# Softmax denominators of the self-attention: which adds run on VectorE, which on TensorE, and when the partition sum runs

**Trace summary.** The page is one execution under the profiler, slowest core; times in us unless marked ns, Lnnn a source line. Parts: engine busy times, 40 slices in busy tenths (PEclk is TensorE's granted clock), DMA queues, the critical chain, the costliest instruction groups (busy, mean ns, idle before and its releaser), DMA issues.

```text
span 2619.5 us, 33703 instructions; the slowest of 8 cores (2605.6 to 2619.5 us)
## 1 busy us (share of the span) xinstructions
PE 2446.6 (93%) x11621; PEld 1057.0 (40%) x11852; DVE 1204.4 (46%) x1756; ACT 956.4 (37%) x1243; POOL 51.0 (2%) x100
## 2 busy tenths in 40 slices
PE   5999989999999996679999998999999999999998
PEld 2444433333333332234444443444444444444443
DVE  2666688999898865742222221342112212211121
ACT  3666468988888854341111111211001001100100
POOL 1000000000000000000000000000000000000000
PEclk9999999999999998889999999999999999999999
DMA  9999240000000041314435348415343433433442
GB/s 185 187 183 184 57 91 9 25 20 22 25 17 1 1 97 33 65 33 82 79 65 93 69 73 178 100 37 97 77 85 65 88 73 66 95 65 74 88 97 97
DMA packets 27431, 201.40 MB, mean 77 GB/s; under 512 B 2944, under 2 KB 3200, under 8 KB 15104
## 3 DMA queue, kind: packets, MB, share of 16 engines
q0 software_dynamic: 13824, 153.26, 32.0%
q1 hardware_dynamic: 13440, 45.97, 5.3%
HBM read 344.09 MB, written 8.39 MB: 135 GB/s over the span
## 4 chain that ended last, share of the span: by engine, by line
PE 77%; DVE 11%; issue 5%; ACT 4%; DMA 2%; DVEq 0%; POOL 0%; ACTq 0%; SPq 0%; POOLq 0%
PE psum L288 75%; DVE arena L305 8%; ACT arena L302 3%; DVE arena L326 1%; DMA arena<-xT_own 1%; DMA arena<-xT_all 1%; ACT L302 1%; PE psum L439 1%; DVE arena L329 1%; PE psum L766 1%; PE psum L292 0%; DVE arena L322 0%; DVEq L156 0%; DVE arena L335 0%; POOL arena L285 0%
## 5 line engine op out<-in xcount | busy, mean ns | idle before, releaser
L288 PE MATMUL psum<-arena 128*128 128x512 bf16 (+2 forms) x10493 | 2386.3, 381 | 136.9 <-DVE arena L305 49.5
L288 PEld LDWEIGHTS psum<-arena 128*128 128x128 bf16 (+1 forms) x10724 | 1025.9, 100 | 1455.2 <-issue 347.1
L302 ACT ACTIVATE arena<-psum 128x1024 bf16<-128x1024 f32 (+2 forms) x806 | 673.2, 869 | 1246.4 <-PE psum L288 1189.7
L305 DVE TENSOR_TENSOR arena<-arena 128x1024 f32<-128x1024 f32 (+5 forms) x974 | 724.6, 744 | 451.0 <-ACT arena L302 354.6
L305 DVE TENSOR_TENSOR arena<-arena,psum 128x512 f32<-128x512 f32 x304 | 208.9, 688 | 794.4 <-PE psum L288 736.9
L302 ACT ACTIVATE arena<-arena 128x512 f32<-128x512 f32 (+7 forms) x186 | 162.3, 887 | 170.5 <-DVE arena L305 68.6
L302 ACT ACTIVATE arena<-psum,arena 128x256 f32<-128x256 f32 (+4 forms) x213 | 82.7, 433 | 52.9 <-PE psum L288 39.6
L326 DVE RECIPROCAL arena<-psum 128x128 f32<-128x128 f32 x96 | 87.6, 936 | 6.7 <-PE psum L288 5.6
L302 ACT ACT_TABLE_LOAD x38 | 48.8, 1283 | 75.5 <-DVE arena L305 27.7
L326 DVE RECIPROCAL arena<-arena 128x4 f32<-128x4 f32 (+4 forms) x63 | 26.0, 412 | 107.2 <-ACT arena L302 107.2
L322 DVE SCALAR_TENSOR_TENSOR arena<-arena 128x512 bf16<-128x512 f32 (+1 forms) x88 | 58.3, 697 | 1.0
(11 more groups left out here) (23 smaller groups left out, 52.0 us busy)
## 6 DMA issues: line engine op xcount, KB each, us to landing
arena<-wp POOLq DMA_DIRECT2D x16, 2048.0 KB, 14.8
arena<-wup POOLq DMA_DIRECT2D x16, 2048.0 KB, 13.3
arena<-wdn POOLq DMA_DIRECT2D x16, 2048.0 KB, 12.5
arena<-xT_all POOLq DMA_DIRECT2D x30, 1024.0 KB, 10.5
arena<-wq SPq DMA_DIRECT2D x16, 512.0 KB, 8.2
arena<-xT_own SPq DMA_DIRECT2D x16, 512.0 KB, 3.6
arena<-wout POOLq DMA_DIRECT2D x4, 2048.0 KB, 17.8
arena<-xT_own SPq DMA_DIRECT2D x8, 1024.0 KB, 34.8
```

Source lines behind the costliest of these rows:

```text
L288: P.add("pe", lambda e: e.matmul(out.ap, lhsT=lhsT.ap, rhs=rhs.ap, start=start, stop=stop), reads=[lhsT, rhs], writes=[out])
L302: P.add("act", lambda e: e.activation(out=out.ap, in_=in_.ap, func=func, **kw), reads=rds, writes=[out])
L305: P.add(eng, lambda e: e.tensor_tensor(out=out.ap, in0=in0.ap, in1=in1.ap, op=op), reads=[in0, in1], writes=[out])
```

**Starting point.**

| | before |
|---|---|
| time, median of 3 runs | 2621.13 us |
| the profiled execution's own time | 2621.09 us |
| its span on the slowest core | 2619.5 us |
| PE, DVE, ACT busy over the span | 93%, 46%, 37% |
| self-attention: first and last quad start | 381.8 and 944.4 us |
| 600 to 700 us: PE, DVE, ACT busy | 93.80, 90.28, 87.65 us |
| 1200 to 1300 us: PE, DVE, ACT busy | 99.53, 24.53, 13.13 us |

**Reference program.**

```python
q = q * HEAD_DIM ** -0.5
s = jnp.einsum('bqgrd,bkgd->bgrqk', q, k).astype(jnp.float32)
p = jax.nn.softmax(s, axis=-1).astype(v.dtype)
o = jnp.einsum('bgrqk,bkgd->bqgrd', p, v)
```

**Change tried.** Before, the first tile of every group went to VectorE. The second went to VectorE in every fourth group and to TensorE in the other three, so a unit had 24 held tiles and 6 quads. After, VectorE adds the first tile of each group, always 128x512, and TensorE gets the second of every group: 32 held tiles and 8 quads. The accumulator has one half instead of two, so the add of its halves at the end of a unit goes. The deferred steps of a unit (partition sum, four reciprocals, multiply) move from groups 2, 5, 8, 11, 14, 17 of the next unit to groups 6, 9, 11, 13, 15, 18.

```diff
-    accw = [B(188 + 4 * i, [2, 512], F32) for i in range(2)]
+    accw = [B(188 + 2 * i, [512], F32) for i in range(2)]
...
-        both = gp % 4 == 3
         if gp == 0:
-            COPY(acc[0], pb[0])
-        elif gp == 3:
-            TT(acc[0], acc[0], pb[0], ALU.add)
-            COPY(acc[1], pb[1])
-        elif both:
-            TT(acc.all(), acc.all(), pb.all(), ALU.add)
+            COPY(acc.all(), pb[0])
         else:
-            TT(acc[0], acc[0], pb[0], ALU.add)
-        if not both:
-            held.append(pb[1])
+            TT(acc.all(), acc.all(), pb[0], ALU.add)
+        held.append(pb[1])
...
         if len(held) == 4:
-            quad(lb, held, gp < 6, gp >= 28)
+            quad(lb, held, gp == 3, gp == NP - 1)
             held = []
...
-            TT(lsum.all(), acc[0], acc[1], ALU.add)
-            TT(lsum.all(), lsum.all(), PS(lb), ALU.add)
+            TT(lsum.all(), acc.all(), PS(lb), ALU.add)
...
-            deferred = [(2 + 3 * i, f) for i, f in enumerate(mk())]
+            deferred = list(zip((6, 9, 11, 13, 15, 18), mk()))
```

**Predicted.** Three nearly level engines with VectorE lagging bound attention; afterwards ScalarE and TensorE share the limit. Units of 33.2 instead of 35.5 us save 2.3 x 16 = 37 us, giving 2584 us, range 2562 to 2610 us.

**Outcome.** Faster: a run takes 1.1% less time than it did.

| | before | after |
|---|---|---|
| time, median | 2621.1 us | 2590.2 us |
| ratio | 1 | 0.9885, 95% interval 0.9856 to 0.9914 |
| the profiled execution's own time | 2621.09 us | 2589.15 us |
| its span on the slowest core | 2619.5 us | 2587.6 us |

The change makes the kernel 31 us faster by these medians, and 1.15% by the ratio.

The account below looks back on a forecast made before the run.

Parts of the forecast that it names:

- VectorE is the limit before, and loses about 5 us a unit: In self-attention, VectorE lags the other engines; fewer adds and one copy less save about 5 us per unit, gaps included.
- What remains is 0.96 us a group, and 2.2 us for the F32 matmul and jitter, 33.2 us in all: Attention unit after: 31 us of groups limited by ScalarE and TensorE, plus 2.2 us, giving 33.2 us instead of 35.5.
- Two new quads a unit cost 11 us: On TensorE in attention, each added quad delays the matmuls behind it by 0.33 us: 0.7 us per unit, 11 us in all.
- The wait for the partition sum goes because four more groups pass before it: At each attention unit's F32 partition-sum matmul, TensorE's 1.5 us wait for VectorE goes through the later place.
- The way to the other side: In attention, TensorE itself is the limit, waits return elsewhere and the two quads cost 11 us more: 2632 us.

**Why the prediction was right: the size of the gain, and the terms behind it.**

The main cause of the gain of 31 us is that VectorE's work in a unit, with the gaps between adds that depend on each other, took longer than the other two engines needed, and no longer does. Before, a unit took 35.5 us, of which VectorE was busy 32.1 us (90.5%); it waited for ScalarE only 3.7 us in 380 us and was behind when a unit ended. After, it is busy 27.3 us of 33.9 us (80.7%), and waits for ScalarE 46.2 us in 380 us. TensorE's rows show 93% before, which is more than VectorE's 90.5%, but such rows also cover time in which it waits. When a useless copy and seven useless adds of 512 a unit were given back to VectorE in the kernel after, the time rose from 2590.2 to 2598.2 us. With the add of two accumulators at the unit's end on top, it rose to 2611.0 us. So 21 of the 31 us came back with VectorE's work alone (23 us by the ratios to the kernel before, timed beside each); TensorE's work and the order of the steps were untouched. In units 2 to 10, which also carry three `h_step` operations of VectorE each, all of it came back: 35.6 us a unit against 35.7 us in the kernel before and 33.9 us after, although TensorE has two quads more a unit than before. Of the 10 us that did not come back, most lies in unit 1, where the old order made the first partition sum wait 3.71 us for VectorE (38.9 us against 34.0 us), and in units 12 to 15, which carry no `h_step` (34.6 against 34.1 us each). The order alone, put into the old kernel, changed its time by no more than noise (2616.4 us against 2621.1 us).

A part of the gain came by way of the clock. In the kernel before TensorE's granted clock fell to its lower level (0.50, 1.2 GHz) two or three times in the attention of each core, on core 0 with waits for VectorE of 3.71, 1.83 and 4.61 us, and in the kernel after on no core. One such fall made a unit 0.8 us longer (36.45 against 35.65 us), and on core 3 the last one made the last sum and the matmuls behind it take 16.60 instead of 14.91 us. From these rows I estimate the share at 3 to 5 of the 31 us. No run separates it from the waits themselves.

- **The time.** I forecast 2584 us, a gain of 37 us; it was 2590.2 us, a gain of 31 us, inside the range of 2562 to 2610 us. That it came so close is in part luck, since the errors below partly cancel.
- **VectorE is the limit before, and loses about 5 us a unit.** Right. Its busy time fell by 4.8 us a unit. That only 1.6 us of it reached the unit is because TensorE and ScalarE then need 33.9 us themselves. With half of the extra load given back to VectorE, the unit stayed at 33.9 us and the kernel at 2592 us.
- **What remains is 0.96 us a group, and 2.2 us for the F32 matmul and jitter, 33.2 us in all.** Too small by 0.7 us, the term of the sum that was mis-sized. I had taken the pace from matmuls between two quads, which leaves out the quads themselves, eight times 0.33 us or 2.6 us a unit, and had counted them only as a loss to be set against other gains. The 2.2 us for the F32 matmul and jitter were in turn too much: four groups with their quad take 4.07 to 4.18 us and the four with the partition sum 4.99 us, 0.8 to 0.9 us more. The two errors partly cancel, and leave 33.9 us a unit. Over 16 units that is 11 us less gain than forecast.
- **What made up for it.** From the last quad to the next stage it took 22.0 us before and 16.2 us after, since the last unit's partition sum waits 1.0 instead of 4.6 us for VectorE, and since the clock no longer falls behind that wait (1.7 us). I had not counted this.
- **Two new quads a unit cost 11 us.** They cost 7 us: with the two left out again the kernel took 2583.2 us. A quad delays the matmuls behind it by 0.33 us, but only 0.18 us of it shows in the length of a unit, and 0.22 us in the whole time. ScalarE's exponentials run on meanwhile, with gaps of 0.22 to 0.28 us around a quad, and probably hide the rest.
- **The wait for the partition sum goes because four more groups pass before it.** This reason was wrong. VectorE's lighter load takes the wait away. With the old order put back the new kernel took 2585.87 and 2588.45 us, and TensorE's wait for VectorE stayed away. With the new order alone the old kernel took 2616.4 us, ratio 0.9991 (0.9975 to 1.0006): the wait turned into waits of ScalarE for VectorE, and the last unit's wait grew from 4.61 to 7.63 us. Only in unit 1 did the later place help, by 4.6 us (38.9 to 34.3 us); units 2 to 10 took 35.7 us in either order.
- **The way to the other side, TensorE as the only limit and 2632 us.** It did not come. After the change, TensorE and ScalarE are nearly level: with exponentials of 917 instead of 1021 ns the unit fell from 33.9 to 32.7 us and the kernel to 2570.7 us.

**What to carry to other kernels.**

When several engines are nearly level, work out for each what it needs for one unit of work, gaps between dependent instructions included, and compare with the next slowest engine: the gain of unloading the slowest is the difference of the two, not the work that was taken away, and more work on an engine below that line cost nothing that could be measured here. A wait at a unit's end that comes from an engine that is behind on the whole was not cured here by doing the step later: it came back as another engine's wait for buffers, and grew at the end of the stage, where nothing hides it. Units of the same kernel that carry different loads show which engine is the limit without a new run. Take the pace of a repeating pattern over a whole period, with the odd instruction in it, and look at the first unit and at the stage's end separately. Read the granted clock in short stretches behind each long wait, for a stretch of 100 us can show 1.00 while others beside it hold falls.

**What the runs showed of the hardware that was not expected.**

One add of 1024 columns takes 1.216 us and two of 512 take 2 x 0.683 = 1.366 us by their rows, but in the old kernel with the new order the split of seven wide adds a unit changed neither the unit (35.2 us) nor the time (2616.4 us in both). In VectorE's timeline (kernel with its load put back) two adds that don't depend on each other, and behind them one that does:

```profile
603.38 1.29 DVE L305 TENSOR_TENSOR arena<-arena 128x512 f32<-128x512 f32 x2 [0.17 <-DVE arena L305]
...
607.05 0.69 DVE L305 TENSOR_TENSOR arena<-arena 128x512 f32<-128x512 f32 x1 [0.17 <-DVE arena L305]
```

The pair takes 1.29 us, less than twice 0.683, so the rows of neighbours overlap by about 0.08 us. An add that needs the result before it starts 0.17 us after its end. The Trainium skill, "VectorE: DVE Perf Modes", section The TRN2 errata, says that VectorE pays a fixed cost per instruction, so that a large tile pays it once and small tiles pay it each. The durations agree (1.366 - 1.216 = 0.15 us more for two), but the time of this kernel does not show it.

TensorE was shown 99% busy after the change, while its sixteen matmuls between quads took 3.8 to 3.9 us there and 3.65 us when ScalarE got faster. So a matmul's row also fills time in which TensorE in fact waits.

The clock did not fall behind every wait: after one of 1.83 us it fell to 0.50 on core 0, and after the same wait in the same unit it stayed at 1.00 on core 4; after one of 1.87 us a unit earlier on core 0 it stayed too.
